# Weighting the values of two attention branches with V as the resident operand in two column tiles

## What was changed

`pairs` now puts the four heads of one key/value head and one key tile into a group. In `weigh`, V (128 keys x 64 features) is the operand held in the array and the turned probabilities of four heads (512 columns) move; the two key/value heads use the two halves of the array's columns (`tile_position`) and write the two halves of bank 3's partitions. One call handles two groups, so there are 6 calls of 2 products per layer instead of 12 calls of 4. The result of a step has features on the partitions: ScalarE copies it to a ring buffer (`copy_o`), TensorE turns it back by four transposes into bank 3 (`turn_o`), and VectorE reads it in another order of heads. Calls of `weigh` move in TensorE's program, `turn_o` and `copy_o` are put into those of TensorE and ScalarE, and two semaphores move to the layers' own set.

```diff
     def pairs(n, g):
-        nk = STEPS[n][1] + 1
-        return [((4 * g + b) // nk, (4 * g + b) % nk) for b in range(4)]
+        return [(HPG * (g % NG) + j, g // NG) for j in range(HPG)]
+    LAST_GROUP = [sum(GROUPS[:n + 1]) - 1 for n in range(len(STEPS))]
+    def o_features(n):
+        return pt[:, LAST_GROUP[n] % NRING]
...
                 def take_p(k):
                     if k >= NRING:
                         act.wait_ge(S["weighed"], was("weighed") + k - NRING + 1)
+                    if k - NRING in LAST_GROUP:
+                        act.wait_ge(S["o_turned"], was("o_turned") + LAST_GROUP.index(k - NRING) + 1)
...
+                def copy_o(n):
+                    act.wait_ge(S["weighed"], was("weighed") + LAST_GROUP[n] + 1)
+                    nc.scalar.copy(o_features(n), view(B[3][:, :], HPG, P)).then_inc(S["o_copied"], 1)
...
                 take_p(1)
                 exps(1)
+                copy_o(0)
                 take_p(2)
...
                 nc.scalar.activation(tr, tr, ACT.Sqrt, scale=0.25).then_inc(S["uq_ready"], 1)
+                copy_o(1)
                 exps(2)
...
+                copy_o(2)
                 exps(3)
                 nsa_gate(1)
                 for k in range(8, 12):
                     take_p(k)
+                copy_o(3)
...
                 def weigh(k):
                     n, g = groups[k]
                     br, m = STEPS[n]
+                    key = g // NG
                     if g == 0 and n:
                         pe.wait_ge(S["o_taken"], was("o_taken") + (1, 2, 4)[n - 1])
-                    pe.wait_ge(S["pt_ready"], was("pt_ready") + k + 1)
-                    for b, (h, key) in enumerate(pairs(n, g)):
-                        mm = nc.tensor.matmul(B[3][:, h * HD:(h + 1) * HD], pt[:, k % NRING, b], vsw[:, key, br, h // HPG],
-                                              start=key == 0, stop=key == m)
-                    mm.then_inc(S["weighed"], 1)
+                    pe.wait_ge(S["pt_ready"], was("pt_ready") + k + NG)
+                    for v in range(NG):
+                        nc.tensor.matmul(B[3][HD * v:HD * (v + 1), :], vsw[:, key, br, v], pt[:, (k + v) % NRING].rearrange("p b t -> p (b t)"),
+                                         start=key == 0, stop=key == m, tile_position=(0, HD * v)).then_inc(S["weighed"], 1)
+                def turn_o(n):
+                    pe.wait_ge(S["o_copied"], was("o_copied") + n + 1)
+                    for j in range(HPG):
+                        t = nc.tensor.transpose(B[3][:, j * P:(j + 1) * P], o_features(n)[:, j], ident)
+                    t.then_inc(S["o_turned"], 1)
...
                 turn_p(1)
-                weigh(0)
...
                 rg_tile(2)
+                weigh(0)
                 turn_p(2)
-                weigh(1)
...
+                turn_o(0)
                 turn_p(3)
                 rg_tile(3)
                 weigh(2)
-                weigh(3)
...
                         mm = nc.tensor.matmul(B[1][:, at:at + NG * 16], qt[:, m, j], kct.rearrange("p g b -> p (g b)"), start=True, stop=True)
+                    if m == 0:
+                        turn_o(1)
...
                 turn_p(5)
+                turn_p(6)
                 weigh(4)
-                turn_p(6)
-                weigh(5)
                 turn_p(7)
-                weigh(6)
...
+                weigh(6)
                 pe.wait_ge(S["sgn_ready"], was("sgn_ready") + 1)
                 nsa_gate(1)
-                weigh(7)
+                turn_o(2)
...
                 turn_p(9)
-                weigh(8)
...
                 turn_p(10)
-                weigh(9)
+                weigh(8)
                 turn_p(11)
+                out_of_rg(0, 1)
                 weigh(10)
-                out_of_rg(0, 1)
-                weigh(11)
                 pe.wait_ge(S["sgn_ready"], was("sgn_ready") + 2)
                 turn_yb(0)
+                turn_o(3)
                 out_of_rg(1, 0)
...
-                dve.wait_ge(S["weighed"], was("weighed") + sum(GROUPS[:1]))
-                take(1, 1, 0, B[3], True)
+                dve.wait_ge(S["o_turned"], was("o_turned") + 1)
+                take(1, 1, 0, turned, True)
```

More of the change, by code:

```diff
@@ L228, in layers_part @@
         th_ready aa_ready uq_in uq_ready ya_ready scores masked exp_done p_transposed pt_ready weighed o_taken
-        yb_ready yb_transposed ybt_ready out_done x_added dve_step pool_step first_ss first_step first_rstd zeroed""".split()
+        yb_ready yb_transposed ybt_ready out_done x_added dve_step pool_step first_ss first_step first_rstd zeroed
+        rows_in norm_in o_copied o_turned""".split()
     S, layer_sems = semaphores(nc, ctx, names)
@@ L260, in layers_part @@
                      th_ready=4, aa_ready=4, uq_in=1, uq_ready=1, ya_ready=4, scores=4, masked=4, exp_done=32, p_transposed=12, pt_ready=12,
-                     weighed=12, o_taken=6, yb_ready=2, yb_transposed=2, ybt_ready=2, out_done=4, x_added=4)
+                     weighed=12, o_taken=6, yb_ready=2, yb_transposed=2, ybt_ready=2, out_done=4, x_added=4, o_copied=4, o_turned=4)
     compressed_hidden = view(B[1][:, 448:512], 2, CHUNK)[:, :, 0:NG * NB]
@@ L306, in _ @@
             load_tokens(1)
-            sp.dma_start(norm_g, a["norm_g"].rearrange("l (p c) -> p l c", c=KC)).then_inc(mem["norm_in"], 16)
+            sp.dma_start(norm_g, a["norm_g"].rearrange("l (p c) -> p l c", c=KC)).then_inc(S["norm_in"], 16)
             w_query = win[0, :, COL_Q:COL_KC].rearrange("(p c) n -> p c n", c=KC)
@@ L312, in _ @@
                 at = l * NROWS
-                sp.dma_start(rows[at + ROW_CONV:at + ROW_CB], a["conv_w"][l].rearrange("k (i p) -> (k i) p", p=P)).then_inc(mem["rows_in"], 16)
+                sp.dma_start(rows[at + ROW_CONV:at + ROW_CB], a["conv_w"][l].rearrange("k (i p) -> (k i) p", p=P)).then_inc(S["rows_in"], 16)
                 for r, n in ((ROW_CB, "conv_b"), (ROW_BR, "rg_br"), (ROW_BI, "rg_bi"), (ROW_LAM, "rg_lambda")):
-                    sp.dma_start(rows[at + r:at + r + 4], a[n][l].rearrange("(i p) -> i p", p=P)).then_inc(mem["rows_in"], 16)
+                    sp.dma_start(rows[at + r:at + r + 4], a[n][l].rearrange("(i p) -> i p", p=P)).then_inc(S["rows_in"], 16)
                 for r, n in ((ROW_PEK, "cmp_pe_k"), (ROW_PEV, "cmp_pe_v")):
-                    sp.dma_start(rows[at + r:at + r + LP], a[n][l].rearrange("(l t) d -> l (t d)", t=2)).then_inc(mem["rows_in"], 16)
+                    sp.dma_start(rows[at + r:at + r + LP], a[n][l].rearrange("(l t) d -> l (t d)", t=2)).then_inc(S["rows_in"], 16)
             load(KV_S, win[0, :, COL_KC:COL_KW])
@@ L581, in _ @@
                     query(1)
-                    pe.wait_ge(mem["rows_in"], 16 * 7 * DEPTH)
+                    pe.wait_ge(S["rows_in"], 16 * 7 * DEPTH)
                     nc.tensor.transpose(B[7][:, 0:P], rows, ident).then_inc(S["rows_transposed"], 1)
@@ L834, in _ @@
                 scale_tokens(0, m)
-            dve.wait_ge(mem["norm_in"], 16)
+            dve.wait_ge(S["norm_in"], 16)
             for m in range(MT):
@@ L906, in mask, with take @@
                     V.tensor_scalar(negmax[:, n % 2], rowmax[:, n % 2], -SCALE, None, ALU.mult).then_inc(S["masked"], 1)
-                def take(n, br, m, bank, first):
+                def take(n, br, m, o, first):
                     after(V.reciprocal(rden, den[:, m, br]))
@@ L912, in take @@
                                                  ALU.add, ALU.mult))
-                    o = bank[:, :].rearrange("p (h d) -> p h d", h=NH)
-                    by = shape(coef[:, m, br].unsqueeze(2), P, NH, HD)
+                    heads = lambda t: t.rearrange("p (g j) d -> p g j d", g=NG)
+                    by = shape(coef[:, m, br].rearrange("p (g j) -> p g j", g=NG).unsqueeze(3), P, NG, HPG, HD)
                     if first:
-                        V.tensor_tensor(yb[:, m], o, by, ALU.mult).then_inc(S["o_taken"], 1)
+                        V.tensor_tensor(heads(yb[:, m]), o, by, ALU.mult).then_inc(S["o_taken"], 1)
                         dve.wait_ge(S["o_taken"], was("o_taken") + n)
                     else:
-                        V.tensor_tensor(tmp, o, by, ALU.mult).then_inc(S["o_taken"], 1)
+                        V.tensor_tensor(heads(tmp), o, by, ALU.mult).then_inc(S["o_taken"], 1)
                         dve.wait_ge(S["o_taken"], was("o_taken") + n)
                         after(V.tensor_tensor(yb[:, m], yb[:, m], tmp, ALU.add))
+                turned = B[3][:, :].rearrange("p (j g d) -> p g j d", j=HPG, g=NG)
+                of_compressed = B[1][:, :].rearrange("p (g j d) -> p g j d", j=HPG, g=NG)
                 def finish(m):
@@ L971, in _ @@
                 after(V.scalar_tensor_tensor(cv, ti, 1.0, cv, ALU.add, ALU.mult))
-                dve.wait_ge(S["weighed"], was("weighed") + sum(GROUPS[:2]))
-                take(2, 2, 0, B[3], False)
+                dve.wait_ge(S["o_turned"], was("o_turned") + 2)
```

(15 more changed lines are left out.)

## The program it belongs to

```python
BATCH, SEQ, D_MODEL, N_HEADS, N_KV, HEAD_DIM = 1, 256, 1024, 8, 2, 64   # HPG = 4 heads per key/value head
SEL_LEN, SEL_TOPN, WINDOW = 64, 16, 512
...
    s_w = jnp.einsum('bghqd,bgkd->bghqk', qb, kwb) * scale
    p_w = masked_softmax(s_w, m_w)
    o_w = jnp.einsum('bghqk,bgkd->bghqd', p_w.astype(vwb.dtype), vwb)
    return gb[..., 0:1] * o_c + gb[..., 1:2] * o_s + gb[..., 2:3] * o_w
```

## Baseline

| what | value |
|---|---|
| time, median of 3 runs | 1420.24 us (1419.28 to 1423.72) |
| the profiled execution's own time | 1426.89 us |
| its span in the profile | 1425.1 us |
| TensorE busy over the span | 1072.2 us (75%) |
| TensorE busy, 120 to 160 us and 260 to 300 us | 40.00 of 40.00 us each |
| TensorE busy, 220 to 260 us | 39.78 of 40.00 us |
| ScalarE busy, 220 to 260 us | 26.96 us |
| VectorE busy, 220 to 260 us | 27.31 us |
| chain that ended last | DMA 54%, PE 21%, DVE 1%, ACT 0% |

### One profiled run, no edit

The page is one execution under the profiler, slowest core; times in us unless marked ns, Lnnn a source line. Parts: engine busy times, 40 slices in busy tenths (PEclk is TensorE's granted clock), DMA queues, the critical chain, the costliest instruction groups (busy, mean ns, idle before and its releaser), DMA issues.

```text
span 1425.1 us, 34630 instructions
## 1 busy us (share of the span) xinstructions
PE 1072.2 (75%) x15426; PEld 770.3 (54%) x15426; DVE 341.6 (24%) x971; ACT 217.9 (15%) x598; POOL 65.2 (5%) x115
## 2 busy tenths in 40 slices
PE   7999999999998998965665665665665665665665
PEld 4776587645886676744444444444444443444443
DVE  2563256411673451110111101010111101111111
ACT  1163117301441122100000000000000000000001
POOL 1100010000111100000000000000000000000000
PEclk9999999999999999989889888889889888889888
DMA  9742245133130789999999999999999999999997
GB/s 301 267 168 72 92 150 206 31 131 123 60 120 4 267 346 430 427 432 431 430 433 431 431 432 430 432 431 431 433 430 432 432 431 432 431 430 433 429 431 324
DMA packets 69472, 463.37 MB, mean 325 GB/s; under 512 B 14853, under 2 KB 18342, under 8 KB 44454
## 3 DMA queue, kind: packets, MB, share of 16 engines
q1 hardware_dynamic: 65232, 459.77, 77.8%
q10 hardware_dynamic: 4182, 2.74, 0.7%
HBM read 461.45 MB, written 1.05 MB: 325 GB/s over the span
## 4 chain that ended last, share of the span: by engine, by line
DMA 54%; PE 21%; issue 1%; DVE 1%; ACT 0%; POOL 0%; SPq 0%; POOLq 0%; DVEq 0%
DMA weight_slots<-in_exp_w_down_dram 54%; PE bank L2544 4%; PE bank L1460 3%; PE bank L2529 2%; PE bank L1475 1%; PE bank L2521 1%; PE bank L1455 1%; PE bank L1909 1%; PE bank L1696 1%; PE bank L2561 1%; PE bank L2507 0%; PE bank L1677 0%; PE bank L1554 0%; PE bank L1784 0%; PE bank L1684 0%
## 5 line engine op out<-in xcount | busy, mean ns | idle before, releaser
L2529 PE MATMUL bank<-weight_slots,work_region 128*32 128x128 f32 x5120 | 182.5, 303 | 121.2 <-DMA weight_slots<-in_exp_w_up_dram 99.5
L2529 PEld LDWEIGHTS bank<-weight_slots,work_region 128*32 128x32 f32 x5120 | 157.2, 122 | 148.1 <-DMA weight_slots<-in_exp_w_up_dram 109.5
L2544 PE MATMUL bank<-weight_slots,work_region 128*32 128x256 f32 x1376 | 112.5, 478 | 88.4 <-DMA weight_slots<-in_exp_w_down_dram 84.3
L2529 PE MATMUL bank<-work_region 128*32 128x128 f32 x2560 | 91.3, 303 | 60.7 <-DMA work_region<-in_exp_w_up_dram 50.6
L2544 PEld LDWEIGHTS bank<-weight_slots,work_region 128*32 128x32 f32 x1376 | 57.9, 131 | 129.4 <-issue 88.0
L2529 PEld LDWEIGHTS bank<-work_region 128*32 128x32 f32 x2560 | 78.6, 122 | 73.9 <-DMA work_region<-in_exp_w_up_dram 55.7
L2456 ACT COPY work_region<-bank 128x256 f32<-128x256 f32 x64 | 23.8, 372 | 597.0 <-PE bank L2544 597.0
L2732 DVE TENSOR_SCALAR work_region<-work_region 128x128 f32<-128x128 f32 x128 | 38.5, 344 | 276.6 <-PE bank L2552 276.6
L548 PE MATMUL bank<-weight_slots,normed_features 128*128 128x512 f32 (+2 forms) x272 | 94.4, 504 | 0.0
L2743 DVE TENSOR_TENSOR work_region<-work_region,bank 128x128 f32<-128x128 f32 x64 | 23.9, 373 | 287.4 <-PE bank L2529 287.4
L2544 PE MATMUL bank<-work_region 128*32 128x256 f32 x672 | 56.7, 491 | 45.2 <-DMA work_region<-in_exp_w_down_dram 44.5
(11 more groups left out here) (441 smaller groups left out, 1218.6 us busy)
## 6 DMA issues: line engine op xcount, KB each, us to landing
weight_slots<-in_exp_w_up_dram SPq DMA_DIRECT2D x42, 2048.0 KB, 40.8
weight_slots<-in_exp_w_down_dram SPq DMA_DIRECT2D x42, 2048.0 KB, 40.4
weight_slots<-in_exp_w_gate_dram SPq DMA_DIRECT2D x41, 2048.0 KB, 41.4
work_region<-in_exp_w_gate_dram SPq DMA_DIRECT2D x22, 2048.0 KB, 41.4
work_region<-in_exp_w_up_dram SPq DMA_DIRECT2D x21, 2048.0 KB, 40.7
work_region<-in_exp_w_down_dram SPq DMA_DIRECT2D x21, 2048.0 KB, 40.4
weight_slots<-in_w_in_dram SPq DMA_DIRECT2D x15, 2048.0 KB, 9.9
weight_slots<-in_w_out_dram SPq DMA_DIRECT2D x6, 2048.0 KB, 7.9
```

Of the source, the lines that this page charges most:

```text
L2529: mm = nc.tensor.matmul(B[bank][BLK * j:BLK * (j + 1), 0:P], x[:, c], w[:, c, j * P:(j + 1) * P], start=c == 0, stop=c == KC - 1, tile_pos ...
L2544: mm = nc.tensor.matmul(B[7][BLK * j:BLK * (j + 1), 0:256], hidt[u][:, BLK * k:BLK * (k + 1)], w_down[u][:, k, j * 256:(j + 1) * 256], sta ...
```

## Measured

Run time went up by 0.89%.

| | before | after |
|---|---|---|
| time, median of 5 runs | 1420.57 us | 1433.82 us (1431.55 to 1435.95) |
| ratio after to before | | 1.0089, 95% interval 1.0075 to 1.0103 |
| the profiled execution's own time | 1426.89 us | 1432.04 us |
| its span | 1425.1 us | 1430.3 us |

The change costs 13 us. It uses the second layer, where TensorE ran at its full granted clock in the kernel before.

What follows compares the result with a forecast made beforehand. The prediction took TensorE to bound the kernel where the change acts. It summed -7 us of work, +4.5 us at the second turning and +3 us of smaller waits to about +0.5 us: 1421 us, range 1415.5 to 1426.5 us.

Steps and rivals of the forecast that it cites:

- 7 us less work on TensorE: Products with V, both layers: 23.8 us removed, 12.6 us of new steps and 4 us of transposes added; 7 us saved.
- the wait at the second turning: Halfway through the compressed scores, TensorE waits for ScalarE's copy behind the square root: 2.2 us per layer, 4.5 in all.
- smaller waits: TensorE waits at group 6's transpose (0.7 us) and the first and last turnings (0.3 and 0.5): 3 us for two layers.
- The column tiles: In each new step, two 512-column products in separate column tiles overlap: 0.9 to 1.1 us instead of 1.75 us.
- The turnings: Eight added turnings on TensorE, each four 128-column transposes: 0.4 to 0.6 us each, 4 us in all.
- the old products: The 96 narrow products removed from TensorE, taken as 23.8 us busy over two layers.
- the group of transposes that now follows another without a product between them: The transpose of group 6 behind that of group 5 on TensorE: a wait of 0.7 us.
- the last turning: The last turning on TensorE waits for its ScalarE copy: 0.5 us.
- the first turning: The first turning on TensorE waits for its ScalarE copy: 0.3 us.

## Looking back

### Why the prediction of no change was wrong

**The main cause.** The changed kernel is slower because TensorE, at the turning back of the second step's result, waits 1.5 us in each layer for a ScalarE copy that is queued behind a table load and a square root, and because its granted clock then falls from 1.00 (2.4 GHz) to 0.50 (1.2 GHz) for some 7 us (250 to 257 us in the second layer). With the copy moved ahead of the square root, and nothing else, the changed kernel took 1422.7 us instead of 1433.8; the kernel before took 1421.2 beside it. Wait and clock together so cost about 11 of the 13 us. With the wait's idle time filled by useless products the changed kernel took 1426.6 us, so most of the 11 us, some 7, is the clock; the trace of the second layer gives 3.3 us for the clock and 1.8 us for the delay. And a wait of 1.1 us in each layer, put alone into the kernel before, took it from 1421.2 to 1428.1 us.

**The step that failed.** The forecast was a sum: 7 us less work on TensorE, 4.5 us for the wait at the second turning, 3 us for smaller waits, so +0.5 us, with 1415.5 to 1426.5 us as its range. The wait was named, at the right place and for the right reason (the copy stands behind the square root). But it was priced by its own length alone. From start to start, the turning behind the wait took 0.68 us instead of the 0.47 us with the copy moved, the second half of the compressed scores 1.57 instead of 0.81, and the product of the attention's gate behind them (16 passes of 512 columns) 9.35 instead of 6.95: 3.4 us in the second layer for which the sum had no term. For two layers that is nearly 7 us, which alone takes +0.5 us out of the range. A sign of it stood in the profile of the kernel before, whose first layer lost the clock at this very place (last section); the forecast took its times there from the second layer. The Trainium skill (TensorE: Matmul & The Clock Gate, Part 1) states that an idle TensorE is taken down to 1.2 GHz and a busy one back to 2.4 GHz. The trace agrees at this place, with 0.50 behind the wait and 1.00 where the wait was filled or removed; the last section shows a fall without a wait, and a wait without a fall.

**The wait's own length.** Forecast 2.2 us in each layer, measured 1.51: TensorE came to the turning at 248.3, ScalarE's copy ended at 249.8. The forecast's own two times, 241.7 for TensorE and 243.7 for the copy, are 2.0 us apart and not 2.2. Counted from the start of the recurrent unit's gate tile (`rg_tile`) in front, the copy ended where it was forecast (7.1 us against 7.2), while TensorE came 0.4 us later (5.6 against 5.2). The wait was oversized by 1.4 us over both layers; this error hid a part of the others.

**The saving in work.** Forecast 7 us. The column tiles did overlap, as forecast: a step of two products, four passes of 0.44 us, took 1.01 us from start to start (estimate 0.9 to 1.1). Against one after the other that is 4 x 0.44 / 1.01 = 1.7 times for two tiles. The Trainium skill (TensorE: Matmul & The Clock Gate, Part 3: Packing small matmuls) gives 2.38 times for three column tiles; three were not run here. The turnings took 0.44 to 0.64 us at the full clock, as forecast. But the old products were taken at their busy time, 23.8 us, in which the end of one group overlaps the start of the next piece. From start to start they took 10.7 us in the second layer, 21.4 in two. Against 6 x 1.01 + 2.0 us of turnings per layer, the saving is 2.6 us in the second layer, 5.3 in two and not 7.

**The small waits.** Forecast 3 us for two layers. In the second layer there are 0.77 us at the group of transposes that now follows another without a product between them (forecast 0.7), 0.32 us at a product with V soon behind it, and about 0.3 us at the last turning, with the first turning hardly waiting. A wait of 0.67 us was not foreseen: the scores of the third step start earlier since no product with V stands before them, and the gate tile behind them then waits for VectorE to have applied the gate tiles before it. Moving work out of the way of an engine that has to wait for the same thing anyway gains nothing. That makes 2.1 us per layer, 4.2 us and not 3.

**What the change is worth without the long wait.** With the copy moved ahead of the square root, the second layer's stretch from the second set of gate products to the last turning of tokens takes 88.15 us (220.84 to 308.99), against 87.41 us before (221.01 to 308.42) and 93.20 us as changed (226.35 to 319.55). The saving of 2.6 us is so used up by the 2.1 us of small waits and, by subtraction, some 1.2 us in gaps of a tenth or two in front of the new products (the gate tile in front of one took 3.55 us to the next start instead of 3.46). These last were not tested one by one, and no run shows their cause. Twice the second layer's 0.74 us gives +1.5 us, and 1422.7 against 1421.2 us were measured (0 to 3.6 us by the interval). Without the wait the forecast's other terms, -7 and +3, gave -4 us: so they were off by 5 to 6 us as well, and the change would have saved nothing even without the wait. Of the whole 13 us (11 to 15 by the interval) the two layers' stretches hold 2 x 5.8 = 11.6 us; the rest, some 1.7 us, is within the interval and was not traced to a cause.

### What to carry to other kernels

A wait on a saturated TensorE can cost twice: its length, and the work behind it at half clock until the clock returns. It did so at one place of this kernel and not at another, so look at the granted clock behind the wait, since the busy share stays full, and price both cases in a forecast. When a change adds a round trip over another engine, look at what that engine's program has in front of the new copy, here a table load and a square root, and put the copy ahead of them; where that can't be done, even useless products in the gap can pay, as they did here by some 7 us. And take what a group of products is worth from start to start on the timeline, not from its busy time.

### What the runs showed of the hardware that was not expected

**A short wait was enough.** With a wait of 1.11 us in each layer put alone into the kernel before, halfway through the compressed scores, the second layer's granted clock fell to 0.50 right behind it, and the gate's product took 9.79 us instead of 7.11.

**The clock also fell without a wait.** In the profiled execution of the kernel before, first layer, it fell at the end of the narrow products of the compressed scores (32 columns each), with TensorE busy all the time. The first rows are stretches (stretch in us; its length; PE, PEld, DVE, ACT, POOL busy; granted clock of TensorE; DMA share; GB/s), the last is the gate's product there (start us, us):

```profile
96.00:97.00 1.00, 1.00 (x12) 1.00 (x10) 0.97 (x2) 0.99 (x2) 0.00 (x0) 1.00 0.72 217
97.00:98.00 1.00, 1.00 (x9) 1.00 (x9) 0.90 (x4) 0.98 (x2) 0.00 (x0) 0.82 1.03 403
98.00:99.00 1.00, 1.00 (x2) 0.43 (x2) 0.95 (x2) 0.99 (x2) 0.00 (x0) 0.50 1.04 401
...
97.62 8.81 PE L548 MATMUL bank<-weight_slots,normed_features 128*128 128x512 f32 x16
```

The second layer, with the same instructions in the same order, kept 1.00.

**And a longer wait did not bring it down.** In the second layer of the same execution TensorE waits 1.42 us for VectorE in front of the first set of the recurrent unit's gate products (L638), and the clock stays at 1.00 (the same columns):

```profile
215.31 1.97 PE L638 MATMUL bank<-work_region 128*128 128x256 f32 x8 [1.42 <-DVE work_region L889]
...
214.00:216.00 2.00, 0.69 (x3) 0.67 (x4) 1.90 (x10) 0.00 (x0) 0.00 (x0) 1.00 1.05 404
216.00:218.00 2.00, 2.00 (x13) 1.79 (x13) 1.14 (x11) 1.49 (x4) 0.00 (x0) 1.00 1.05 410
```

So the length of a wait alone does not decide. At the place of the fall products of 32 columns stand directly in front of the wait, and narrow ones behind it; at the other place products of 128 columns stand in front and products of 256 behind. Whether that makes the difference was not tested and stays open. So does how often the kernel before loses its clock in the first layer, as only one of its executions has a trace here.
